# Two neighbouring chunks of an expert's weights in one 4-MB transfer, up to the 26th expert

## The chip, the core and the metric

The kernel runs on one NeuronCore of one Trainium2 chip. The metric is the device time of one execution, in microseconds (us); before the change the median of 3 runs is 3455.36 us (3453.45 to 3458.37).

## What is computed

Two transformer blocks on 256 tokens of width 1024, in float32. The first block is attention (dilated and sliding-window) and then a mixture of experts: every token goes to 4 of 32 experts, each a SwiGLU network with three 1024x1024 matrices. The second block modulates, mixes (in two layers: a chunked MLP, then gated linear attention) and runs PEER, a retrieval from a table of experts, twice. The change touches the loading of the experts' weights alone. Cut to what matters there:

```python
N_EXPERTS, TOP_K, D_FF, SWIGLU_LIMIT, SWIGLU_ALPHA = 32, 4, 1024, 7.0, 1.702
# for the tokens routed to expert e:
g = min(x @ w_gate[e] + b_gate[e], LIMIT)
u = clip(x @ w_up[e] + b_up[e], -LIMIT, LIMIT)
y += weight * (((u + 1) * g * sigmoid(ALPHA * g)) @ w_down[e] + b_down[e])
```

The weights of one expert are 12 MB, of all experts 384 MB, and each is read once from HBM.

## The kernel before, in words

**The ring.** All large weights of the front part of the kernel pass through a ring of six slots in SBUF, `m.ring` [128, 6, 4096] float32: 16 KB of each partition, 2 MB a slot. Class `Ring` (L137) holds a list of chunks, in the order in which they are used, each with its slot. SyncE (SP) issues their transfers in this order in `Ring.load` (L148 to L155; the `dma_start` is L154): for each chunk it waits until the chunk that had the slot before has been used (semaphore `chunk_used{slot}`), and issues one DMA of 2 MB with rows of 16 KB, whose completion adds 16 to `chunk_in{slot}`. The readers wait for that count in `Ring.wait` (L160) and give the slot back with `used` or `done` (L166, L169). As SP is in order, a chunk that can't be issued yet holds up all behind it.

**The order of the chunks** is written in `program` (L4236 to L4264). Forty chunks of the attention stage and of the modulation go first, then expert by expert `moe{e}.{c}`, c = 0 to 5: two chunks each of w_gate, w_up and w_down. In eight experts (`CONTEXT_AT`, L990: 3, 5, 8, 11, 15, 17, 23, 25) one more chunk stands ahead of c = 4, `context0` to `context7`: weights of the second block, which is computed for the context tokens beside the experts. Chunk number n lies in slot n % 6, up to the first chunk of expert 26 (`FIVE_FROM`); from there slots 1 to 5 go round. So the eight context chunks shift the experts' chunks by one slot each.

**One expert on TensorE** (`expert`, L1682). The chunks c = 0 to 3 are multiplied in `halves` (matmuls at L1662), one after the other, and each gives its slot back with its last matmul. Then come, without any chunk: the gathering of the tokens of a later expert (L1628), transposes (L1707, L1714), the scattering of the results of the expert before (L1653), and what `beside.upto(e)` has for this expert: where there is a context chunk, its products (`wide`, L1091, through the helper at L185), 32 matmuls in six of the eight cases. After these come c = 4 and 5. A context chunk is given back by ScalarE or VectorE once they have read its products (`ring.done`, L1184, L1216, L1304).

**Around it.** The host's `layout` (L4297) lays the experts' weights out as [32, 6, 128, 4096], so that a chunk is 128 rows of 16 KB, one behind the other in HBM. GpSimd starts the next stage, the gathers of PEER, after the last but one chunk of expert 31 has landed (L1562 and L1563). A second pass over the experts (`body`, L1577) runs only if an expert has more than 64 tokens.

Of the kernel before, what the change touches and what calls it, by code (L numbers as in the profile page):

```python
# [23 lines left out]
P = 128  # L24
D = 1024
KT = D // P
# [21 lines left out]
NE, TOPK, SLOTS = 32, 4, 64  # L48
PASSES = T // SLOTS
PER_EXPERT = 6  # L50
# [9 lines left out]
SLOT = KT * 512  # L60
NSLOT = 6


class Marks:


    def __init__(self, nc, ctx):
        self.nc, self.ctx, self.sems, self.n, self.spare = nc, ctx, {}, {}, []
# [68 lines left out]
class Ring:  # L137


    def __init__(self, marks, mem, chunks):  # L140
        self.marks, self.mem, self.chunks, self.sent = marks, mem, chunks, 0
        self.at, self.uses, self.nth = {}, [0] * NSLOT, []
        for n, (name, _, _, slot) in enumerate(chunks):
            self.at.setdefault(name, n)
            self.nth.append(self.uses[slot])
            self.uses[slot] += 1

    def load(self, sp, end):  # L148

        for n in range(self.sent, min(end, len(self.chunks))):  # L150
            _, src, size, slot = self.chunks[n]
            if self.nth[n]:
                sp.wait_ge(self.marks(f"chunk_used{slot}"), self.nth[n])
            sp.dma_start(self.mem[:, slot, 0:size], src).then_inc(self.marks(f"chunk_in{slot}"), 16)  # L154
        self.sent = max(self.sent, min(end, len(self.chunks)))  # L155

    def slot(self, name, i=0):
        return self.chunks[self.at[name] + i][3]
# [1 line left out]
    def wait(self, pe, name, i=0, k=KT):  # L160
        n = self.at[name] + i
        slot = self.chunks[n][3]
        pe.wait_ge(self.marks(f"chunk_in{slot}"), 16 * (self.nth[n] + 1))
        return self.mem[:, slot, :].rearrange("p (k j) -> p k j", k=k)

    def used(self, ins, name, i=0):  # L166
# [824 lines left out]
FIVE_FROM = 26  # L991


def first_weights(d):

    return [d["a_w_in"][i] for i in range(4)] + [d["a_w_out"][i] for i in range(2)] + [d["w_q"][0, i] for i in range(2)]
# [519 lines left out]
def moe(nc, d, m, M, banks, ring, mod, router):  # L1516
# [28 lines left out]
    def largest(eng):  # L1545

        eng.wait_ge(M("late_count"), 1)
        return eng.value_load(m.count[0:1, 0:1], min_val=0, max_val=T)

    def overflow(eng, count, body):  # L1550
        with eng.If(count > SLOTS):
            for p in more:
                body(p)

    with nc.Block() as block:

        @block.gpsimd
        def _(pool):
            for i in range(N_MOD - LATE_MODS, N_MOD):
                mod.store(pool, i)  # L1560
            pool.wait_ge(M("idx_ready"), 1)
            end = ring.at[f"moe{NE - 1}.{PER_EXPERT - 2}"]  # L1562
            pool.wait_ge(M(f"chunk_in{ring.chunks[end][3]}"), 16 * (ring.nth[end] + 1))  # L1563
            for n in range(EARLY):
                gather_rows(nc, pool, d, m, M, 0, n, 0, n)

        @block.sync
        def _(sp):
            context.begin(sp)
            for n in passed:  # L1570
                sp.sem_clear(M(n))
            count = largest(sp)
            for e in range(NE):
                ring.load(sp, ring.at[f"moe{e}.{PER_EXPERT - 1}"] + 1)
                context.sync(sp, e)

            def body(p):  # L1577
                if p == 1:
                    for s in (3, 4, 5):
                        ring.wait_empty(sp, s, last)  # L1580
                with sp.Fori(0, NE) as e:
                    for c in range(PER_EXPERT):

                        sp.wait_ge(M(f"more_used{(c + 3) % PER_EXPERT}"), e + ((p - 1) * NE + 1 + c // 3))
                        sp.dma_start(m.ring[:, 3 + c % 3, :], d["moe"][bass.ds(e, 1), c, :, :].rearrange("e p j -> (e p) j"))\
                            .then_inc(M(f"more_in{c}"), 16)
                if p == PASSES - 1:
                    for c in range(PER_EXPERT):
                        sp.wait_ge(M(f"more_used{c}"), (PASSES - 1) * NE + 1)

            overflow(sp, count, body)
            for s in (1, 3, 4, 5):
                ring.wait_empty(sp, s, last)
            Late.begin(sp, d, m, M)
            for n in range(2):
                side_load(sp, d, m, M, n)
# [430 lines left out]
def gather_rows(nc, pool, d, m, M, layer, n, pair, k):  # L2027
    pool.indirect_dma_start(row_buffer(m, n), None, d[f"uv{layer}"], bass.IndirectOffsetOnAxis(m.idx[:, pair % 2, k:k + 1], 0))\  # L2028
        .then_inc(M(f"uv_in{n % BUFS}"), 16)
# [493 lines left out]
def side_load(sp, d, m, M, n):  # L2523

    src = first_weights(d)
    if n >= 2:
        sp.wait_ge(M(f"side_used{n % 2}"), n // 2)
    sp.dma_start(m.ring[:, SIDE[n % 2], :], src[n]).then_inc(M(f"side_in{n % 2}"), 16)
# [1707 lines left out]
def program(nc, d, out):  # L4236
    with ExitStack() as ctx:
        m = Memory(nc, ctx)
        d = dict(d, mod=nc.dram_tensor("mod_rows", [2, 2, 6 * D], F32, kind="Internal").ap())
        M = Marks(nc, ctx)  # L4240
        banks = Banks(M)
        front, sent = [], 0
        for n in range(N_IN):
            front.append((f"w_in{n}", d["w_in"][n], SLOT))
            end = MODS_BEHIND[n]
            front += [(f"w_mod{u}", d["w_mod"][u], SLOT) for u in range(sent, end)]
            sent = end
        front += [("w_proj_a", d["w_proj_a"], 2 * D)]
        front += [("w_proj_b", d["w_proj_b"][n], SLOT) for n in range(2)]
        front += [("w_out", d["w_out"][n], SLOT) for n in range(2)]  # L4250
        front += [(f"w_mod{u}", d["w_mod"][u], SLOT) for u in range(4 * (N_MOD - LATE_MODS), 4 * N_MOD)]
        context = first_weights(d)
        for e in range(NE):
            for c in range(PER_EXPERT):
                if c == 4 and e in CONTEXT_AT:
                    front.append((f"context{CONTEXT_AT[e]}", context[CONTEXT_AT[e]], SLOT))
                front.append((f"moe{e}.{c}", d["moe"][e, c], SLOT))
        six = 1 + [name for name, _, _ in front].index(f"moe{FIVE_FROM}.0")
        chunks = [(*chunk, n % NSLOT) for n, chunk in enumerate(front[:six])]
        chunks += [(*chunk, 1 + n % (NSLOT - 1)) for n, chunk in enumerate(front[six:])]  # L4260
        chunks += [(f"b_in{n}", d["b_w_in"][n], SLOT, slot) for n, slot in ((0, 0), (1, 3), (3, 4), (4, 4), (5, 5))]
        chunks += [("b_w_out", d["b_w_out"][n], SLOT, n) for n in range(2)]
        chunks += [("w_q1", d["w_q"][1, n], SLOT, slot) for n, slot in enumerate((2, 5))]
        ring = Ring(M, m.ring, chunks)  # L4264
        mod = Modulation(nc, d, m, M, banks, ring)
        router = attention(nc, d, m, M, banks, ring, mod)
        moe(nc, d, m, M, banks, ring, mod, router)
        ending = peer(nc, d, m, M, banks, ring, 0, 0)
        gla(nc, d, m, M, banks, ring, ending, out)
# [27 lines left out]
def layout(i):  # L4297
# [3 lines left out]
    w_in = np.concatenate([qa, ka, pair_heads(qb, 1), kb, va, vb, ga, gb], axis=1)  # L4301

    moe = np.stack([i[n][0] for n in ("w_gate", "w_up", "w_down")], 1).reshape(NE, PER_EXPERT, KT // 2, P, D)
    moe = moe.transpose(0, 1, 3, 2, 4).reshape(NE, PER_EXPERT, P, SLOT)
    out = {
        "x": i["x"][0],
        "xT": i["x"][0].T.reshape(KT, P, T).transpose(1, 0, 2),
# [55 lines left out]
```

## Time and profile before

| | |
|---|---|
| median of 3 runs | 3455.36 us |
| the profiled execution: its own time | 3457.49 us |
| its span in the profile | 3455.7 us |
| TensorE busy | 3108.1 us (90%) |
| VectorE busy | 1946.3 us (56%) |
| mean transfer rate over the span | 396 GB/s |
| chunks of the experts | 192 transfers of 2 MB, median 20.2 us from issue to landing |
| the experts' stage | from about 290 us to 1306 us of the span |

How to read it: the profile is of one execution. Busy time is the union of an engine's instructions. A transfer's time from issue to landing includes its wait behind transfers issued before it, which run on the same 16 DMA engines; a long one is a queue ahead of it and not a slow transfer.

### The profile page before, as it was taken

To read this page: it belongs to the slowest core of one execution; us is meant where nothing else is said; L and a number is where in the kernel's file an instruction comes from. 1 tells how busy PE (TensorE), PEld (TensorE's weight loads), DVE (VectorE), ACT (ScalarE), POOL (GpSimd) and SP (SyncE) were. 2 spreads that over 40 slices of the span, in tenths; PEclk is the share of its full clock that TensorE was granted. 3 is DMA by queue.
4 is the path that set the end of the run, shared out by engine and by line. 5 is a ranking of instruction groups with operands and counts; after the bars stand their busy time and mean duration, and the time that the engine had idled before them with its cause. 6 is when DMAs were issued, how large, how long until landed. Compare 5 with 4: busy or idle time off the path is not lost. (4 is left out here: it accounts for less than half of the span.)

```text
span 3455.7 us, 33482 instructions
## 1 busy us (share of the span) xinstructions
PE 3108.1 (90%) x10964; PEld 1403.0 (41%) x10964; DVE 1946.3 (56%) x4286; ACT 1139.6 (33%) x3062; POOL 887.8 (26%) x802
## 2 busy tenths in 40 slices
PE   9999999999989987999989879889887998987777
PEld 7574333433434432443345323333332643432222
DVE  7765213222331236776776777667765478667665
ACT  1332111111111113444344544555343334444333
POOL 0000000000000003444444444445442034444442
PEclk9999999999999998999999999999999999999999
DMA  9838999999999999999999999999998479999997
GB/s 403 369 136 349 426 427 427 427 428 427 426 428 427 423 427 411 399 422 422 399 421 417 419 419 421 409 411 415 416 421 343 158 307 419 419 420 421 412 421 330
DMA packets 155956, 1366.85 MB, mean 396 GB/s; under 512 B 18461, under 2 KB 18973, under 8 KB 24450
## 3 DMA queue, kind: packets, MB, share of 16 engines
q0 software_dynamic: 111360, 805.46, 56.4%
q1 hardware_dynamic: 44418, 559.19, 38.8%
q8 instruction: 90, 1.47, 0.2%
q14 instruction: 88, 0.72, 0.1%
HBM read 1363.04 MB, written 1.15 MB: 395 GB/s over the span
## 5 line engine op out<-in xcount | busy, mean ns | idle before, releaser
L3541 PE MATMUL ps<-sb_arena,sb_diag 128*128 128x512 f32 x3072 | 1470.8, 618 | 259.5 <-ACT sb_diag L3520 257.4
L2028 POOL DMA_INDIRECT sb_arena<-in_uv,sb_idx x768 | 863.3, 1124 | 2150.6 <-PE ps L3541 1043.4
L3476 DVE SCALAR_TENSOR_TENSOR sb_arena<-sb_arena,sb_H 128x1024 f32<-128x1024 f32 x768 | 941.4, 1226 | 581.8 <-DMA sb_arena<-in_uv,sb_idx 398.0
L3541 PEld LDWEIGHTS ps<-sb_arena,sb_diag 128*128 128x128 f32 x3072 | 561.3, 193 | 1116.4 <-issue 557.2
L1662 PE MATMUL ps<-sb_ring,sb_arena 128*64 128x512 f32 x3072 | 679.2, 594 | 35.2 <-DMA sb_ring<-in_moe 35.1
L3509 ACT ACTIVATE sb_act<-sb_dots 128x1 f32<-128x1 f32 x768 | 154.8, 202 | 987.5 <-DVE sb_arena L3476 982.7
L1662 PEld LDWEIGHTS ps<-sb_ring,sb_arena 128*64 128x64 f32 x3072 | 215.5, 137 | 461.6 <-issue 387.6
L3520 ACT ACTIVATE sb_diag<-sb_consts,sb_act 128x128 f32<-128x128 f32 x768 | 308.4, 402 | 29.7 <-PE ps L3541 4.7
L3515 ACT ACTIVATE sb_act<-sb_act,sb_wts 128x1 f32<-128x1 f32 x768 | 226.2, 295 | 24.9
L1868 DVE CAST sb_arena<-sb_arena 128x512 bf16<-128x512 f32 x31 | 13.3, 427 | 291.5 <-ACT sb_arena L1802 291.5
L1894 DVE TENSOR_SCALAR sb_arena<-ps 128x512 f32<-128x512 f32 x32 | 22.1, 692 | 186.5 <-PE ps L1662 186.5
L185 PE MATMUL ps<-sb_ring,sb_arena 128*128 128x512 f32 x256 | 111.6, 593 | 3.0 <-DVE sb_arena L897 1.6
L1772 ACT ACTIVATE sb_arena<-ps 128x512 f32<-128x512 f32 x32 | 19.1, 597 | 255.7 <-PE ps L1628 255.7
L1883 DVE TENSOR_SCALAR sb_arena<-ps 128x512 f32<-128x512 f32 x32 | 22.1, 691 | 135.4 <-PE ps L1662 135.4
L1778 ACT ACTIVATE sb_arena<-sb_arena 128x512 f32<-128x512 f32 x32 | 20.2, 630 | 232.4 <-DVE sb_arena L1883 232.4
L1802 ACT ACTIVATE sb_arena<-ps,sb_arena 128x512 f32<-128x512 f32 x31 | 21.3, 687 | 219.0 <-PE ps L1662 219.0
L349 DVE SCALAR_TENSOR_TENSOR sb_arena<-sb_ring,sb_wts,sb_arena 128x2048 f32<-128x2048 f32 x38 | 87.5, 2348 | 1.4 <-DVE sb_arena L349 1.1
L2678 PE MATMUL ps<-sb_ring 128*128 128x512 f32 x192 | 86.4, 593 | 0.0
L185 PE MATMUL ps<-sb_arena,sb_ring 128*128 128x256 f32 x352 | 76.9, 379 | 0.6 <-issue 0.5
L185 PEld LDWEIGHTS ps<-sb_ring,sb_arena 128*128 128x128 f32 x256 | 47.9, 190 | 61.9 <-issue 58.0
L1628 PEld LDWEIGHTS ps<-sb_arena,sb_X 128*128 128x128 f32 x512 | 59.6, 191 | 27.1 <-issue 24.3
L185 PEld LDWEIGHTS ps<-sb_arena,sb_ring 128*128 128x128 f32 x352 | 66.5, 190 | 10.1 <-issue 1.2
(460 smaller groups left out, 2653.6 us busy)
## 6 DMA issues: line engine op xcount, KB each, us to landing
sb_ring<-in_moe SPq DMA_DIRECT2D x192, 2048.0 KB, 20.2
sb_ring<-in_w_mod SPq DMA_DIRECT2D x24, 2048.0 KB, 14.6
sb_ring<-in_w_in SPq DMA_DIRECT2D x10, 2048.0 KB, 15.0
sb_ring<-in_a_w_in SPq DMA_DIRECT2D x8, 2048.0 KB, 16.7
sb_ring<-in_w_q SPq DMA_DIRECT2D x6, 2048.0 KB, 13.1
sb_arena<-in_uv,sb_idx POOLq DMA_INDIRECT x768, 14.6
sb_ring<-in_b_w_in SPq DMA_DIRECT2D x6, 2048.0 KB, 8.4
sb_ring<-in_a_w_out SPq DMA_DIRECT2D x4, 2048.0 KB, 15.0
```

Of the source, the lines that this page charges most:

```text
L185: last = nc.tensor.matmul(out, lhs, rhs, start=i == 0, stop=i == len(pairs) - 1)
L349: ins = nc.vector.scalar_tensor_tensor(out=out, in0=w[:, k, :], scalar=scale, in1=out, op0=ALU.mult, op1=ALU.add)
L1628: last = nc.tensor.matmul(m.ps[:, 7, k * P:(k + 1) * P], m.X[:, t, c:c + P], x.both[:, t, :], start=t == 0, stop=t == TT - 1)
L1662: last = nc.tensor.matmul(m.ps[n * SLOTS:(n + 1) * SLOTS, bank, :], lhs(k + KT // 2 * (c % 2), n), w[:, k, n * 512:(n + 1) * 512], start=f ...
L1883: nc.vector.tensor_scalar(x.g, m.ps[:, 4, :], LIMIT, None, ALU.min).then_inc(M(name("g_ready", p)), 1)
L2028: pool.indirect_dma_start(row_buffer(m, n), None, d[f"uv{layer}"], bass.IndirectOffsetOnAxis(m.idx[:, pair % 2, k:k + 1], 0))\
L2678: last = nc.tensor.matmul(m.ps[:, where[0], :], lhs(k), w[:, k, :], start=k == 0, stop=k == KT - 1)
L3476: nc.vector.scalar_tensor_tensor(out=u, in0=u, scalar=1.0, in1=m.H[:, order[i], :], op0=ALU.mult, op1=ALU.mult, accum_out=m.dots[:, n_ % P ...
L3509: nc.scalar.activation(a, m.dots[:, n_ % PK:n_ % PK + 1], ACT.Gelu_apprx_tanh).then_inc(M("gelu_done"), 1)
L3515: nc.scalar.activation(a, a, ACT.Copy, scale=m.wts[:, pair % 2, k:k + 1]).then_inc(M("act_ready"), 1)
L3520: nc.scalar.activation(m.diag[n_ % DIAGS], m.const("ident"), ACT.Copy, scale=a).then_inc(M("diag_ready"), 1)
L3541: last = nc.tensor.matmul(out[h], m.diag[n_ % DIAGS], uv[b][:, D + h * 512:D + (h + 1) * 512], start=opens, stop=ends)
```

## The change

`layout` puts two neighbouring chunks side by side: [32, 3, 128, 2, 4096], so that a partition's rows of chunk c and c + 1 (c even) are 32 KB in one piece. `Ring.load` issues the two as one DMA of 4 MB into slots s and s + 1, if the second chunk's slot is the one behind the first's (`paired`); it first waits until both slots are free, and the one semaphore `chunk_in{s}` tells of the landing of both. This holds for the chunks of experts 0 to 25 with c = 0, 2, 4. Where the first lies in slot 5, and from expert 26 on, the chunks come singly as before, with rows of 16 KB, now 32 KB apart in HBM.

```diff
 class Ring:
-    def __init__(self, marks, mem, chunks):
+    def __init__(self, marks, mem, chunks, both):
...
+        self.both, self.landed, loads = both, [], [0] * NSLOT
...
+            if n and self.paired(n - 1):
+                self.landed.append(self.landed[-1])
+            else:
+                loads[slot] += 1
+                self.landed.append((slot, 16 * loads[slot]))
+    def paired(self, n):
+        return n + 1 < len(self.chunks) and self.chunks[n][0] in self.both and self.chunks[n + 1][3] == self.chunks[n][3] + 1
     def load(self, sp, end):
-        for n in range(self.sent, min(end, len(self.chunks))):
-            _, src, size, slot = self.chunks[n]
-            if self.nth[n]:
-                sp.wait_ge(self.marks(f"chunk_used{slot}"), self.nth[n])
-            sp.dma_start(self.mem[:, slot, 0:size], src).then_inc(self.marks(f"chunk_in{slot}"), 16)
-        self.sent = max(self.sent, min(end, len(self.chunks)))
+        end = min(end, len(self.chunks))
+        while self.sent < end:
+            n = self.sent
+            name, src, size, slot = self.chunks[n]
+            count = 2 if self.paired(n) else 1
+            for i in range(n, n + count):
+                if self.nth[i]:
+                    sp.wait_ge(self.marks(f"chunk_used{self.chunks[i][3]}"), self.nth[i])
+            if count == 2:
+                sp.dma_start(self.mem[:, slot:slot + 2, :], self.both[name]).then_inc(self.marks(f"chunk_in{slot}"), 16)
+            else:
+                sp.dma_start(self.mem[:, slot, 0:size], src).then_inc(self.marks(f"chunk_in{slot}"), 16)
+            self.sent = n + count
+    def wait_in(self, eng, n):
+        slot, count = self.landed[n]
+        eng.wait_ge(self.marks(f"chunk_in{slot}"), count)
...
-        pe.wait_ge(self.marks(f"chunk_in{slot}"), 16 * (self.nth[n] + 1))
+        self.wait_in(pe, n)
...
-                front.append((f"moe{e}.{c}", d["moe"][e, c], SLOT))
+                front.append((f"moe{e}.{c}", d["moe"][e, c // 2, :, c % 2, :], SLOT))
...
+        both = {f"moe{e}.{c}": d["moe"][e, c // 2] for e in range(FIVE_FROM) for c in range(0, PER_EXPERT, 2)}
+        ring = Ring(M, m.ring, chunks, both)
...
-    moe = moe.transpose(0, 1, 3, 2, 4).reshape(NE, PER_EXPERT, P, SLOT)
+    moe = moe.reshape(NE, PER_EXPERT // 2, 2, KT // 2, P, D).transpose(0, 1, 4, 2, 3, 5).reshape(NE, PER_EXPERT // 2, P, 2, SLOT)
```

GpSimd's wait at L1563 and the second pass's loads (L1585) are changed to match.

## Rows read from the trace of the kernel before

**Rows 1.** The page: the span, and the rate in 40 equal slices.
```profile
span 3455.7 us, 33482 instructions
...
GB/s 403 369 136 349 426 427 427 427 428 427 426 428 427 423 427 411 399 422 422 399 421 417 419 419 421 409 411 415 416 421 343 158 307 419 419 420 421 412 421 330
```

**Rows 2.** Busy time by stretch; the experts' first part and middle.
```profile
core 0: us, PE busy (x) PEld busy (x) DVE busy (x) ACT busy (x) POOL busy (x), PEclk, DMA share, GB/s
290.00:405.00 115.00, 110.90 (x618) 49.35 (x618) 33.62 (x90) 22.39 (x41) 4.12 (x8) 0.99 1.01 418
405.00:1140.00 735.00, 707.34 (x3472) 295.08 (x3474) 180.13 (x371) 99.54 (x179) 0.00 (x0) 1.00 1.01 427
```

**Rows 3.** SP's own waits, 340 to 1140 us: us in total, times, longest.
```profile
SPq L154 <- PE ps L1662: 593.3, 152, 9.7
```

**Rows 4.** The transfers of 420 to 1280 us: packets, queue, the experts' chunks.
```profile
DMA packets 25515, 366.95 MB, mean 427 GB/s; under 512 B 2826, under 2 KB 2826, under 8 KB 3210
...
sb_ring<-in_moe SPq DMA_DIRECT2D x165, 2048.0 KB, 20.6
```

**Rows 5.** Timeline of TensorE, expert 3: start, length, work, [idle before <-releaser].
```profile
405.85 3.65 PE L1662 MATMUL ps<-sb_ring,sb_arena 128*64 128x512 f32 x16 [0.90 <-DMA sb_ring<-in_moe]
410.74 3.65 PE L1662 MATMUL ps<-sb_ring,sb_arena 128*64 128x512 f32 x16 [1.24 <-DMA sb_ring<-in_moe]
...
424.12 2.05 PE L1628 MATMUL ps<-sb_arena,sb_X 128*128 128x128 f32 x16
...
428.21 13.90 PE L185 MATMUL ps<-sb_ring,sb_arena 128*128 128x512 f32 x32
442.04 7.09 PE L1662 MATMUL ps<-sb_ring,sb_arena 128*64 128x512 f32 x32
```

**Rows 6.** Timeline of GpSimd, the first gather of the stage behind the experts.
```profile
1297.58 1.02 POOL L2028 DMA_INDIRECT sb_arena<-in_uv,sb_idx  x1 [975.37 <-DMA sb_ring<-in_moe]
```

**Rows 7.** The transfers of 3050 to 3150 us, gathers with rows of 8 KB.
```profile
DMA packets 5781, 42.13 MB, mean 421 GB/s; under 512 B 640, under 2 KB 640, under 8 KB 640
...
q0 software_dynamic: 5776, 42.08, 101.2%
```

**Rows 8.** The transfers of 60 to 80 us: packets by size, and one of 768 KB.
```profile
DMA packets 817, 8.51 MB, mean 426 GB/s; under 512 B 218, under 2 KB 218, under 8 KB 346
...
sb_X<-in_dist SPq DMA_DIRECT2D x1, 768.0 KB, 14.6
```

**Rows 9.** Two transfers that were issued while the DMA engines were idle: KB, us to landing.
```profile
sb_ring<-in_w_proj_b SPq DMA_DIRECT2D x1, 2048.0 KB, 8.0
...
sb_ring<-in_w_out SPq DMA_DIRECT2D x1, 2048.0 KB, 7.6
```

**Rows 10.** The first chunk issued behind context0 to context5 each: us to landing.
```profile
sb_ring<-in_moe SPq DMA_DIRECT2D x1, 2048.0 KB, 12.5
...
sb_ring<-in_moe SPq DMA_DIRECT2D x1, 2048.0 KB, 11.8
...
sb_ring<-in_moe SPq DMA_DIRECT2D x1, 2048.0 KB, 11.9
...
sb_ring<-in_moe SPq DMA_DIRECT2D x1, 2048.0 KB, 14.0
...
sb_ring<-in_moe SPq DMA_DIRECT2D x1, 2048.0 KB, 15.4
...
sb_ring<-in_moe SPq DMA_DIRECT2D x1, 2048.0 KB, 10.9
```

**Rows 11.** The chunk before context5: issue and landing; TensorE when it has used it.
```profile
842.20 0.33 SPq L154 DMA_DIRECT2D sb_ring<-in_moe  x1
...
sb_ring<-in_moe SPq DMA_DIRECT2D x1, 2048.0 KB, 20.8
...
867.46 2.05 PE L1628 MATMUL ps<-sb_arena,sb_X 128*128 128x128 f32 x16
```

More of the change, by code:

```diff
@@ L1562, in _ @@
             end = ring.at[f"moe{NE - 1}.{PER_EXPERT - 2}"]
-            pool.wait_ge(M(f"chunk_in{ring.chunks[end][3]}"), 16 * (ring.nth[end] + 1))
+            ring.wait_in(pool, end)
             for n in range(EARLY):
@@ L1584, in body @@
                         sp.wait_ge(M(f"more_used{(c + 3) % PER_EXPERT}"), e + ((p - 1) * NE + 1 + c // 3))
-                        sp.dma_start(m.ring[:, 3 + c % 3, :], d["moe"][bass.ds(e, 1), c, :, :].rearrange("e p j -> (e p) j"))\
+                        sp.dma_start(m.ring[:, 3 + c % 3, :], d["moe"][bass.ds(e, 1), c // 2, :, c % 2, :].rearrange("e p j -> (e p) j"))\
                             .then_inc(M(f"more_in{c}"), 16)
@@ L4263, in program @@
         chunks += [("w_q1", d["w_q"][1, n], SLOT, slot) for n, slot in enumerate((2, 5))]
-        ring = Ring(M, m.ring, chunks)
+        both = {f"moe{e}.{c}": d["moe"][e, c // 2] for e in range(FIVE_FROM) for c in range(0, PER_EXPERT, 2)}
+        ring = Ring(M, m.ring, chunks, both)
         mod = Modulation(nc, d, m, M, banks, ring)
```

## The prediction

> **What bounds the kernel now.** I begin with the page's rate in slices and the busy time by stretch: through the experts' stage the transfers run at 426 to 428 GB/s without a gap, with the DMA share at 1.01 [rows 1, 2]. TensorE is busy there too (707 of 735 us, at a granted clock of 1.00), so the question is which of them waits. SP's waits say that its chunks wait for TensorE to free slots, 593 us of 800 [rows 3]; that looks like a stage bound by TensorE, but the list of transfers shows a median of 20.6 us from issue to landing [rows 4], where a transfer alone takes under 5. So a chunk stands behind three or four others: the DMA engines always have a queue, and SP's wait costs nothing as long as they do. The timeline of TensorE settles it: in expert 3 each chunk's 16 matmuls take 3.65 us and the next group begins 4.89 us after the last, released by the landing [rows 5]. The stage is bound by transfers, 4.9 us per 2 MB, and its end is the landing of the last chunks: the first gather of the next stage starts when `moe31.4` lands [rows 6]. What the DMA engines gain or lose between 290 and 1300 us therefore goes into the time one to one. The chain that ended last covers only a fifth of the span and none of this stage, so I don't use it.
>
> **How full the queue is, and where it is not.** With six slots, what keeps the queue filled is that a slot is refilled as soon as its chunk is used. In the timeline of expert 3 [rows 5] TensorE has used c = 3 at 424.1 us; then come gathers, transposes and the scatter (4 us), 13.9 us for context0, and only at 442.0 us c = 4. For 18 us no slot is given back. The queue lives from what was issued before, and the rows on the chunks issued just after such a hold [rows 10] show how far it drained: 10.9 to 12.5 us to landing in four of them (508.51 us: 11.8; 602.29 us: 11.9), 14.0 and 15.4 in two. For context6 (1068.04 us) the value is again 11.8, for context7 no pair follows.
>
> **The change, part by part.**
>
> *Number of pairs.* Experts 0 to 25 have 78 pairs of (c, c + 1). A first chunk in slot 5 can't be paired; counting slots with one shift for each context chunk, this meets nine of them (experts 4, 5, 8, 9, 10, 16, 17, 24, 25). 69 pairs are left, 138 of the 192 chunks.
>
> *What a pair saves.* Per engine a 2-MB chunk is 8 rows of 16 KB and one small packet that reports the landing, 4.89 us [rows 5]. A gather of 1 MB is 8 rows of 8 KB and one small packet, and runs at 421 GB/s [rows 7]: 2.49 us. If S is the time of 1 MB and F that of nine packets as such, F + 2S = 4.89 and F + S = 2.49: S is 2.40 and F 0.09 us. A pair as 8 rows of 32 KB needs F + 4S = 9.70 instead of 9.79: 0.09 us, over 69 pairs 6 us. Averages over whole stretches, instruction loads included (427 and 421 GB/s, rows 4 and 7), give F = 0.07 and 5 us. Whether the row becomes one packet is not shown for 32 KB; the nearest row is `dist`, 128 rows of 4 x 384 floats, which shows 128 packets between 2 and 8 KB (346 less 218) [rows 8], that is rows of 6 KB in one piece though the pattern has three dimensions. I take the 6 us; if the rows stay 16 KB, only the 69 small packets go (10 ns each, F over nine packets), 0.6 us. Both are the ends of this term.
>
> *What a pair delays at its issue.* SP waits for both slots. Mostly the queue covers it: the first chunk of a pair is issued 3.5 us (one chunk's matmuls) later, with over 15 us of queue ahead. But where the second slot is the one that the context chunk holds, the first can't be issued before the 18 us of hold either. In the kernel before, `moe4.2` is issued at 424 us and `moe4.3`, into context0's slot, at 442.89 us; after, both come at the later time. The same holds for contexts 1, 2, 3, 5 and 6: the chunk behind the hold is a c = 3 whose c = 2 is now tied to it. For context4 the two tied ones are `moe16.4` and `moe16.5` (828.03 us); context7's slot goes to a single chunk of expert 26. The transfer that used to bridge 4.9 us of the hold is missing, so the engines can run dry.
>
> *Price of running dry.* A 2-MB transfer issued to idle engines lands after 8.0 and 7.6 us [rows 9]: 7.8, of which 4.9 is data and 2.9 start and report. A pair then lands 2.9 + 9.8 = 12.7 us after its issue; if the engines had stayed busy it would land when its second chunk does now, I us after the same issue [rows 10]. The idle time is 12.7 - I: 0.2, 0.9, 0.8, -1.3, -2.7, 1.8 and 0.9 for contexts 0 to 6, negative where queue is left.
>
> *What a pair delays at its landing.* TensorE may start c = 2 only when c = 3 has landed as well. Where it waited for every landing [rows 5], c = 3 now starts one chunk's matmuls after its landing (half of 7.09 us less overlap: 3.45), and the context products, the freed slots and the tied pair all come 3.45 us later against the transfers. That adds to each idle time, less what TensorE was late already: nothing for contexts 0 to 2, 4 and 6. For context5, `moe17.3` landed at 842.20 + 20.8 = 863.0 and was done at 867.5 [rows 11], 1.0 us later than its 3.5 us of work need; for context3 the same reading gives 0.4. So: 3.65, 4.35, 4.25, 1.75, 0.75, 4.25, 4.35, together 23.35 us.
>
> *Start of the stage.* `moe0.2` and `moe0.3` go into slots 0 and 1; slot 1 comes free at 311.97 us, and the single chunk issued then lands after 10.9 us (as the last of [rows 10]). The pair lands after 12.6: 1.7 us lost. TensorE doesn't wait for landings there yet, but it waits for landings again from expert 3 on [rows 5].
>
> *Other.* SP's issues become 69 fewer, with nothing to gain behind them. The second pass isn't run. The wait of GpSimd counts the same landing. From expert 26 on the source rows lie 32 KB apart instead of 16; nothing is priced for that.
>
> **Sum:** 23.35 + 1.7 - 6 = 19 us slower. The profiled execution took 3457.5 us (span 3455.7), 2 us over the median; so about 3476.5 for it, and for the median 3455.4 + 19 = 3474.5 us.
>
> The Trainium skill ("SBUF — State Buffer", The DMA setup-cost knee) puts the fixed cost of a transfer at about 2 us. As the refill, in place of the 2.9 us of [rows 9], it would make eight idle times 0.9 us smaller: 12 us slower instead of 19. I stay with the row.
>
> **Rivals.**
> 1. *The rows stay at 16 KB.* For it: nothing shows a 32-KB packet. Then 25 - 0.6: 3480 us. Chance 0.10.
> 2. *The lag at the landing is made up* (an expert's six landings take 29.3 us, TensorE's six chunks 20.7 and the rest of [rows 5] some 4 to 5, which leaves it 3 us or more without context; and the work of other engines shrinks in its waits), so only the positive 12.7 - I count: 0.2 + 0.9 + 0.8 + 1.8 + 0.9 + 1.7 = 6.3, less 6: no change, 3456 us. Against it: in expert 3 TensorE waits for the landing of the very chunk before the hold. Chance 0.09.
> 3. *The other side: the queue never runs dry and the packets alone decide*, 3449.5 us. That needs the pair's issue at least 16.2 us ahead of its former landing (12.7 + 3.45); all seven are at 15.4 or below, five of them at 12.5 or below [rows 10]. Chance 0.05.
> 4. *Each of 69 transfers saved saves its fixed cost*, as a mechanism of this kernel 69 x 2.9 = 200 us, 3255 us. Against it: consecutive chunks land 4.89 us apart [rows 5], which leaves no 2.9 us between them; it lies under the transfer ahead. Chance 0.01. The Trainium skill's rule to coalesce into the largest transfer (same page and section) would, at its 2 us, give 138 us; by the row above the trace disagrees for a queued stream.
> 5. *TensorE becomes the bound in addition*, because its clock falls in waits longer than the 1.24 us seen at full clock; the first stretch had 0.99 instead of 1.00 [rows 2], and 1% of 735 us is 7 us more: 3482 us. Chance 0.05.
>
> **Numbers.** The forecast has 0.70. A measurement of this kernel can tell about 0.2% (7 us) from no change. Faster: rivals 3 and 4, 0.06. Same: rival 2 and the bottom of the forecast, 0.10. Slower: 0.84. The range reaches down to half the lag and the larger saving (25 - 12 - 7 = 6 us, 3461) and up to rival 1 with the lag uncut and some of rival 5 (3486).
>
> **What would show it.** Right: in the slices or short windows, dips in GB/s at some 445, 510, 605, 705, 890 and 1070 us (later ones shifted), 2 to 4 us each; pairs landing 12 to 13 us after issue there; TensorE's longest wait for a chunk in the stage above 2 us, in place of 1.24; half as many packets of larger size; the first gather near 1316 us. Wrong: 427 GB/s throughout and the first gather before 1297 us (rival 3), packets still of 16 KB (rival 1), or a rate above 430 GB/s between the dips, which would mean that size matters beyond F.

## The result, and the profile after

The changed kernel takes 3489.37 us, the median of four runs (3484.76 to 3490.68), against 3456.86 us of the kernel before beside it (3453.45 to 3459.29): a ratio of 1.0091 (95% interval 1.0080 to 1.0103), 32.5 us slower. The forecast was 19 us. The page and the first gather of the profiled execution (3490.31 us), answering to [rows 1] and [rows 6]:

```profile
span 3488.5 us, 33482 instructions
...
GB/s 405 360 135 353 421 368 427 396 418 423 408 431 406 413 426 418 396 422 422 391 421 418 422 418 420 409 412 414 421 420 362 143 305 421 417 421 418 419 421 328
...
q1 hardware_dynamic: 34482, 559.19, 38.3%
...
L1684 PE MATMUL ps<-sb_ring,sb_arena 128*64 128x512 f32 x3072 | 691.1, 604 | 53.0 <-DMA sb_ring<-in_moe 53.0
```

```profile
1329.84 1.02 POOL L2050 DMA_INDIRECT sb_arena<-in_uv,sb_idx  x1 [1007.50 <-DMA sb_ring<-in_moe]
```

The first gather starts at 1329.84 us, 32.3 later than before, and the span is 32.8 longer: the whole loss arises before it. TensorE's group of experts' matmuls waited 53.0 us for landings and took 604 ns a matmul; on the page of before it was 35.2 us and 594 ns. The queue's packets fell from 44418 to 34482. The lines of the code have moved by 22 (L1684 is L1662 of before). The stretches that answer to [rows 2] and the transfers that answer to [rows 4]:

```profile
core 0: us, PE busy (x) PEld busy (x) DVE busy (x) ACT busy (x) POOL busy (x), PEclk, DMA share, GB/s
290.00:405.00 115.00, 110.88 (x604) 50.29 (x604) 33.25 (x90) 21.95 (x40) 4.13 (x8) 0.96 0.99 405
405.00:1140.00 735.00, 687.07 (x3318) 278.94 (x3316) 178.00 (x366) 96.53 (x172) 0.00 (x0) 0.98 0.96 411
```

```profile
GB/s 423 338 420 434 271 438 428 425 433 287 432 435 431 380 421 432 438 424 429 416 412 432 338 433 437 437 419 434 437 424 425 334 438 436 359 429 418 430 428 425
DMA packets 16257, 353.92 MB, mean 412 GB/s; under 512 B 1808, under 2 KB 1808, under 8 KB 2192
...
sb_ring<-in_moe SPq DMA_DIRECT2D x58, 4096.0 KB, 20.4
sb_ring<-in_moe SPq DMA_DIRECT2D x46, 2048.0 KB, 16.5
```

In the second view a slice is 21.5 us. Six of them stand at 271 to 380 GB/s, where contexts 0, 1, 2, 3, 5 and 6 hold their slots, and 359 marks a seventh dip, behind context7. The 412 in the middle is context4. Elsewhere the rate is mostly 416 to 438. Packets fell from 25515 to 16257, so a row of 32 KB does go as one packet. Both engines lost: TensorE is busy 687 us of the 735 in place of 707, and its clock is 0.98.

The first hold, closely. Short windows, then SP's issue of the pair into context0's slot and its landing:

```profile
443.00:446.00 3.00, 3.00 (x8) 1.33 (x7) 0.00 (x0) 0.00 (x0) 0.00 (x0) 1.00 0.99 421
446.00:448.00 2.00, 2.00 (x6) 0.95 (x5) 0.00 (x0) 0.00 (x0) 0.00 (x0) 1.00 0.20 82
448.00:450.00 2.00, 2.00 (x7) 0.53 (x7) 0.00 (x0) 0.60 (x1) 0.00 (x0) 1.00 0.00 0
450.00:452.00 2.00, 2.00 (x12) 0.72 (x10) 0.00 (x0) 0.00 (x0) 0.00 (x0) 1.00 0.94 262
```

```profile
423.09 5.11 SPq L172 DMA_DIRECT2D sb_ring<-in_moe  x2
450.02 6.61 SPq L170 DMA_DIRECT2D sb_ring<-in_moe  x2
```

```profile
sb_ring<-in_moe SPq DMA_DIRECT2D x1, 4096.0 KB, 12.1
```

SP issues nothing between 427.9 us (the second of the first line's two) and 450.02 us, the engines move nothing from about 447 on, and the pair `moe4.2`/`moe4.3` lands 12.1 us after its issue. This is the mechanism of the prediction. What it did not have is seen in the timeline of TensorE at the chunks ahead of contexts 0 and 1:

```profile
414.47 8.58 PE L1684 MATMUL ps<-sb_ring,sb_arena 128*64 128x512 f32 x32 [6.59 <-DMA sb_ring<-in_moe]
424.18 7.09 PE L1684 MATMUL ps<-sb_ring,sb_arena 128*64 128x512 f32 x32 [1.13 <-DMA sb_ring<-in_moe]
...
494.16 9.69 PE L1684 MATMUL ps<-sb_ring,sb_arena 128*64 128x512 f32 x32 [5.27 <-DMA sb_ring<-in_moe]
503.77 2.05 PE L1650 MATMUL ps<-sb_arena,sb_X 128*128 128x128 f32 x16
```

Two chunks are 32 matmuls and take 7.09 us where nothing disturbs them. After a wait of 6.59 us they took 8.58, after one of 5.27 us 9.69. The second of these stands directly ahead of context1. The same ahead of contexts 2, 4 and 7:

```profile
594.57 8.78 PE L1684 MATMUL ps<-sb_ring,sb_arena 128*64 128x512 f32 x32 [2.63 <-DMA sb_ring<-in_moe]
...
821.12 7.09 PE L1684 MATMUL ps<-sb_ring,sb_arena 128*64 128x512 f32 x32 [2.63 <-DMA sb_ring<-in_moe]
...
1139.69 9.49 PE L1684 MATMUL ps<-sb_ring,sb_arena 128*64 128x512 f32 x32 [3.99 <-DMA sb_ring<-in_moe]
```

The windows around context1's, first of the kernel after, then of the kernel before:

```profile
485.00:490.00 5.00, 3.89 (x20) 1.02 (x14) 1.01 (x3) 0.28 (x1) 0.00 (x0) 1.00 0.99 426
490.00:495.00 5.00, 0.84 (x2) 0.29 (x4) 0.89 (x2) 0.34 (x1) 0.00 (x0) 0.76 0.94 400
495.00:500.00 5.00, 5.00 (x16) 1.52 (x14) 0.00 (x0) 0.00 (x0) 0.00 (x0) 0.56 1.02 436
500.00:505.00 5.00, 5.00 (x29) 2.21 (x26) 1.00 (x2) 0.00 (x0) 0.00 (x0) 1.00 0.98 419
```

```profile
490.00:495.00 5.00, 5.00 (x37) 3.34 (x37) 1.71 (x4) 2.04 (x5) 0.00 (x0) 1.00 1.01 429
495.00:500.00 5.00, 5.00 (x13) 2.25 (x12) 0.00 (x0) 0.81 (x1) 0.00 (x0) 1.00 1.00 426
```

The column before the DMA share is the granted clock. It is 0.76 in the window in which the wait ends and 0.56 in the next, so part of them ran at 1.2 instead of 2.4 GHz, and only 16 matmuls fall into the 5 us from 495 on, where 32 in 7.09 us are the full pace. In the kernel before the clock is 1.00 from 312 to 1306 us.

### The profile page after: what moved, and what is told of

It reads as the page before. It is cut to its first block and busy times, and to the rows that moved or that the text cites. A ratio compares the mean times of both kernels' runs of the same rounds, so it can differ in the third digit from the quotient of the medians.

```text
span 3488.5 us, 33482 instructions
## 1 busy us (share of the span) xinstructions
PE 3127.7 (90%) x10964; PEld 1413.9 (41%) x10964; DVE 1945.7 (56%) x4286; ACT 1139.7 (33%) x3062; POOL 891.9 (26%) x802
## 5 line engine op out<-in xcount | busy, mean ns | idle before, releaser
L1684 PE MATMUL ps<-sb_ring,sb_arena 128*64 128x512 f32 x3072 | 691.1, 604 | 53.0 <-DMA sb_ring<-in_moe 53.0
L1684 PEld LDWEIGHTS ps<-sb_ring,sb_arena 128*64 128x64 f32 x3072 | 219.3, 139 | 488.7 <-issue 408.1
L3542 ACT ACTIVATE sb_diag<-sb_consts,sb_act 128x128 f32<-128x128 f32 x768 | 308.4, 402 | 33.1 <-PE ps L3563 8.2
```

What stands on the lines that cost most here:

```text
L1684: last = nc.tensor.matmul(m.ps[n * SLOTS:(n + 1) * SLOTS, bank, :], lhs(k + KT // 2 * (c % 2), n), w[:, k, n * 512:(n + 1) * 512], start=f ...
L3542: nc.scalar.activation(m.diag[n_ % DIAGS], m.const("ident"), ACT.Copy, scale=a).then_inc(M("diag_ready"), 1)
```

## The experiments

All are edits of the kernel after. "Idle" is worked out from the DMA records of the profiled execution: the share of the 16 engines with no packet under way, summed from 290 us to the first gather.

| run | pairs | median us | before | ratio (95%) | idle us |
|---|---|---|---|---|---|
| a1 layout alone | 0 | 3457.09 | 3457.08 | 1.0000 (0.9990 to 1.0009) | 0.6 |
| a2 tie at the issue | 69 | 3467.77 | 3457.08 | 1.0032 (1.0020 to 1.0045) | 7.3 |
| a3 tie at the landing | 69 | 3459.83 | 3457.08 | 1.0012 (1.0002 to 1.0021) | 3.7 |
| a4 both, 2-MB transfers | 69 | 3490.15 | 3457.08 | 1.0101 (1.0084 to 1.0118) | 31.6 |
| b1 without the held pairs | 63 | 3466.01 | 3456.40 | 1.0027 (1.0018 to 1.0037) | 8.9 |
| b2 the held pairs alone | 6 | 3463.37 | 3456.40 | 1.0020 (1.0010 to 1.0029) | 4.9 |
| b3 these and the ones before the hold | 11 | 3487.48 | 3456.40 | 1.0095 (1.0078 to 1.0112) | 30.0 |
| b4 after, long waits filled | 69 | 3484.38 | 3456.40 | 1.0080 (1.0063 to 1.0096) | 28.3 |
| c1 chosen pairs | 49 | 3456.04 | 3456.40 | 0.9995 (0.9986 to 1.0004) | 2.4 |
| c2 as b3, waits filled | 11 | 3482.52 | 3456.40 | 1.0073 (1.0058 to 1.0088) | 27.1 |
| c3 experts 0 to 2 alone | 9 | 3458.57 | 3456.40 | 1.0006 (0.9996 to 1.0015) | 1.4 |

The kernel before has 0.6 us idle, the kernel after 33.5.

**The parts apart.** The change does three things besides its layout in memory: it ties two issues, it ties two landings, and it makes one transfer of two. The first run takes only the layout.

```
-        both = {f"moe{e}.{c}": d["moe"][e, c // 2] for e in range(FIVE_FROM) for c in range(0, PER_EXPERT, 2)}
+        both = {}
```

> Theory A (queue, lag and clock: the 32 us come from tying two chunks together at their issue and at their landing, and from TensorE's clock falling in the longer waits; neither layout nor packet size costs anything). Theory B (the transfers themselves became dearer: rows 32 KB apart, packets of 32 KB). Here the new layout stays, but every chunk comes singly, 128 rows of 16 KB that lie 32 KB apart. A: within 2 us of the kernel before, chunks land 4.89 us apart. B: a good part of the 32 us, chunks further apart than 4.89 us.

Measured: no difference (the interval allows 3 us either way). The rows that now lie 32 KB apart cost nothing that could be measured.

The second issues two 2-MB transfers where both slots are free, each with its own semaphore; a chunk is used as soon as it has landed.

```
-            if count == 2:
-                sp.dma_start(self.mem[:, slot:slot + 2, :], self.both[name]).then_inc(...)
+            for i in range(n, n + count):
+                _, src, size, slot = self.chunks[i]
+                sp.dma_start(self.mem[:, slot, 0:size], src).then_inc(...)
```

> Two 2-MB transfers of 16-KB rows per pair, each with its own semaphore, but SP issues the first only when both slots are free. TensorE starts on the first chunk as soon as that has landed. A: only the drained queue behind the context chunks costs, the positive values of 12.7 - I, without the lag of 3.45 us: 5 to 9 us slower than before; no wait of TensorE over 3 us before expert 4, no fall of its clock. A reading in which the tie at issue alone makes the loss: 25 to 38 us. B: no change.

The third issues chunk by chunk, as before the change, and lets TensorE wait for both landings of a pair.

```
+            count = 1
...
-        slot, count = self.landed[n]
-        eng.wait_ge(self.marks(f"chunk_in{slot}"), count)
+        for slot, count in self.landed[n:n + 2] if self.paired(n) else [self.landed[n]]:
+            eng.wait_ge(self.marks(f"chunk_in{slot}"), count)
```

> Every chunk is issued singly as soon as its slot is free, but TensorE waits for both of a pair before it starts on the first. A: the queue keeps its 4.9-us bridge through the hold, so TensorE's lag of 3.45 us finds queue left almost everywhere: 0 to 4 us slower, though TensorE waits longer (up to 6 us at expert 3) and its clock falls there. A reading in which the clock falls alone make the loss: 10 us or more.

The fourth has both edits.

> Both ties, still as two 2-MB transfers with 16-KB rows: the change without its packets. A: as slow as the changed kernel plus what 69 pairs save (0.08 us each, 5.5 us): 34 to 40 us slower than before, more than the two ties alone add up to. B: close to the kernel before, as the packets are the old ones.

Alone the tie at the issue costs 10.7 us, more than expected, and the tie at the landing 2.7; together 33.1, just below the 34 to 40 expected and as much as the kernel after. TensorE's waits for landings from 340 to 1140 us, in the runs a1, a2, a3 and a4 in this order (us in total, times, longest):

```profile
PE ps L1684 <- DMA sb_ring<-in_moe: 26.3, 24, 1.2
```

```profile
PE ps L1680 <- DMA sb_ring<-in_moe: 32.4, 28, 2.5
```

```profile
PE ps L1677 <- DMA sb_ring<-in_moe: 27.5, 13, 6.4
```

```profile
PE ps L1680 <- DMA sb_ring<-in_moe: 43.8, 20, 6.5
```

The tie at the landing makes the waits long (6.4 us), but with single issues a late release meets a queue that still has the chunk `moe4.2` and its like in it. The tie at the issue takes this chunk out of the queue, and alone it finds TensorE on time: ahead of contexts 0, 1, 2, 4 and 6 the last chunk is used as soon after its landing as in the kernel before. Only both together let the engines run dry by several us: each uses up the slack that the other would need. The idle time at contexts 0, 1, 2 and 5 is 1.2, 1.2, 1.2 and 2.1 us in a2, and 4.3, 7.0, 6.0 and 3.5 in a4. a4 also shows that the size of the transfer has next to no part in the loss.

**Which pairs.** A hold concerns two pairs: the one that goes into the context chunk's slot (the held pair, `moe4.2`) and the one that TensorE uses just ahead of the context products (`moe3.2`). In b1 the held pairs are issued singly.

```
-        return n + 1 < len(self.chunks) and self.chunks[n][0] in self.both and self.chunks[n + 1][3] == self.chunks[n][3] + 1
+        if not (n + 1 < len(self.chunks) and self.chunks[n][0] in self.both and self.chunks[n + 1][3] == self.chunks[n][3] + 1):
+            return False
+        return not any(c[0].startswith("context") for c in self.chunks[n - NSLOT:n + 2 - NSLOT])
```

> The changed kernel, but a pair is not made where one of its slots was held by a context chunk: six of the 69 pairs (moe4.2, 6.2, 9.2, 12.2, 18.2, 24.2) come as two single chunks. A (the loss sits at these six places): 0 to 6 us slower than before instead of 32, the loss at the start of the stage being what is left. A reading in which pairs cost everywhere by landing late: 63 of 69 of the loss stay, 25 us or more.

Most of the loss is gone, but 9.6 us stay, more than expected. The idle time of 8.9 us lies at the start (2.9 up to 405 us) and in many stretches of 0.1 to 0.8 us at and behind the holds. That a late release meets a queue there which is a little too short is how I read them; no run takes it apart.

In b2 only the six held pairs with c = 2 are left (`moe16.4` is not among them), in b3 five pairs ahead of a hold are added.

```
+TIED = [(4, 2), (6, 2), (9, 2), (12, 2), (18, 2), (24, 2)]
...
+        both = {f"moe{e}.{c}": d["moe"][e, c // 2] for e, c in TIED}
```

> Only these six pairs are made (4-MB transfers), all other chunks come singly. TensorE has no lag when it reaches the context work. A: the drained queue alone, 12.7 - I where positive, 4 us, to 9 us if a refill costs a us more than the 2.9 us I took. A reading in which the tie to the held slot is all: 25 us.

```
+TIED = [(4, 2), (6, 2), (9, 2), (12, 2), (18, 2), (24, 2), (3, 2), (5, 2), (8, 2), (11, 2), (23, 2)]
```

> The six, and the five pairs (c = 2, 3) just ahead of a context chunk (experts 3, 5, 8, 11, 23), 11 pairs in all. Now TensorE comes to the context work late by one chunk's matmuls, and by a fall of its clock after a wait of 4 to 6 us. A: 26 to 36 us slower, as much as the 69 pairs, and 20 us or more above b2. A reading without the lag: the same as b2 within 4 us.

Six pairs cost 7.0 us, eleven 31.1, all 69 some 33. The transfers of 420 to 1280 us in b3, and TensorE just ahead of context0:

```profile
GB/s 425 297 440 418 293 426 429 431 427 304 430 428 428 339 414 428 427 428 429 428 427 426 392 424 429 428 427 427 428 437 423 303 424 428 428 427 428 427 429 427
...
sb_ring<-in_moe SPq DMA_DIRECT2D x140, 2048.0 KB, 20.8
sb_ring<-in_moe SPq DMA_DIRECT2D x10, 4096.0 KB, 12.8
```

```profile
420.72 8.93 PE L1685 MATMUL ps<-sb_ring,sb_arena 128*64 128x512 f32 x32 [6.06 <-DMA sb_ring<-in_moe]
```

Five dips to 293 to 339 GB/s, one of 392 at context5, and about the 427 of [rows 4] nearly everywhere else. So eleven pairs reproduce the loss. The sum of the prediction, by its own terms, gives b2 the positive 12.7 - I and b3 the lag as well: 4.6 and 20 us less the packets. b2 is near that (4.3 us more idle time). b3 is 11 us above it, and the row says where: with only this pair tied the wait of 6.06 us stands directly ahead of the hold, and the two chunks take 8.93 us instead of 7.09. At contexts 0, 1, 2, 3 and 6 the lag (read as in the table of the next section) is 5.3, 5.3, 4.9, 6.0 and 5.2 us; at full clock it would be 3.4, at context3 3.1. Put into the prediction's sum for b3 in place of its own lags, the measured ones give 29.8 us, and the six holds have 30.0 us of idle time.

**The clock.** Two runs put work into TensorE's long waits: the two bias matmuls of an output bank, which write the same values again, repeated ahead of the chunk. In b4 that is done at twelve waits of the kernel after, in c2 at five of b3.

```
+FILL = {"3.0": 20, "5.2": 16, "7.2": 7, "8.2": 7, "10.2": 5, "11.2": 5, "13.2": 7, "15.2": 7, "19.2": 7, "20.2": 7, "22.2": 7, "25.2": 12}
...
+                    if p == 0:
+                        for n in [0, 1] * FILL.get(f"{e}.{c}", 0):
+                            nc.tensor.matmul(m.ps[n * SLOTS:(n + 1) * SLOTS, 4 + c // 2, :], x.select[0:96, :],
+                                             x.biases[0:96, c // 2, n * 512:(n + 1) * 512], ...)
```

> The changed kernel, with repeated bias matmuls (the same values written again to the bank that the next chunk adds to) in the twelve waits of TensorE that were over 2 us, so that it doesn't stand idle for longer than about a us. A: the clock doesn't fall between 405 and 1140 us, and where a fall lay ahead of a context chunk (experts 3, 5, 8, 25) its 1.5 to 2.6 us are regained: 6 to 10 us faster than the changed kernel, 22 to 27 us slower than before. A reading in which the falls of the clock are hidden by the waits: no difference from the changed kernel.

b4, the timeline of TensorE and the windows ahead of context1:

```profile
489.73 3.63 PE L1720 MATMUL ps<-sb_arena 96*64 96x512 bf16 x32
494.80 7.09 PE L1685 MATMUL ps<-sb_ring,sb_arena 128*64 128x512 f32 x32 [1.44 <-DMA sb_ring<-in_moe]
```

```profile
490.00:495.00 5.00, 3.56 (x34) 1.80 (x32) 1.89 (x4) 0.63 (x1) 0.00 (x0) 1.00 0.98 419
495.00:500.00 5.00, 5.00 (x25) 1.59 (x22) 0.00 (x0) 0.00 (x0) 0.00 (x0) 1.00 1.01 433
```

The wait is the same 5 us, 3.63 of them filled, and the clock stays at 1.00: the two chunks take 7.09 us instead of 9.69. The idle time at context1 is then 4.4 us, where the kernel after has 7.4 and the prediction 4.35. Over the seven contexts b4 has 25.5 us, the kernel after 28.8, the prediction 23.35. Not every place was cured: at `moe3.0` the 2.1 us left of the wait were still followed by 0.66 in the window of 415 to 420 us, and ahead of context6, where nothing was filled and the kernel after kept full pace, there is a new slow spell:

```profile
1067.67 8.53 PE L1685 MATMUL ps<-sb_ring,sb_arena 128*64 128x512 f32 x32 [2.62 <-DMA sb_ring<-in_moe]
```

In time b4 is 5.0 us below the kernel after, where 6 to 10 were expected. With four runs each the two intervals overlap, so the gain rests more on the traces (5.2 us less idle time) than on the times.

> b3 (11 pairs, 31 us slower than before) with repeated bias matmuls in the five long waits ahead of context chunks, so that TensorE's clock should not fall there. A: the lag of one chunk's matmuls and the drained queue stay, the falls (five of 6.83 us at half clock) go: 15 to 23 us slower than before, 8 to 15 us faster than b3. A reading in which the falls cost nothing: as b3. A reading in which the clock alone makes the lag: 7 us slower, as b2.

Here 5 us came back, where 8 to 15 were expected. The fill did not remove what it was to remove. The same place in c2, then the two chunks ahead of context1 in b3 and in c2:

```profile
490.00:495.00 5.00, 3.05 (x22) 1.27 (x20) 0.69 (x1) 0.00 (x0) 0.00 (x0) 0.97 0.97 413
495.00:500.00 5.00, 5.00 (x20) 1.47 (x18) 0.00 (x0) 0.00 (x0) 0.00 (x0) 0.69 1.01 429
```

```profile
492.40 8.93 PE L1685 MATMUL ps<-sb_ring,sb_arena 128*64 128x512 f32 x32 [5.13 <-DMA sb_ring<-in_moe]
```

```profile
493.42 8.79 PE L1686 MATMUL ps<-sb_ring,sb_arena 128*64 128x512 f32 x32 [1.95 <-DMA sb_ring<-in_moe]
```

28 filling matmuls left a wait of 1.95 us instead of 5.13, but the clock still fell, now while the two chunks ran, and they took 8.79 us in place of 8.93. It is alike at contexts 0 and 2; the lag is 5.1 us at all three, 4.65 at context3, and only at context6 is it back at 3.4. So c2 took away the fall at one of five places and part of another, 3 us by the lags and 2.9 us by the idle time, and it can't say what the clock costs in b3 as a whole. The lags can: they stand 9.8 us above those of full clock, a third of the idle time of b3. That is worked out from the trace and not shown by a run without the falls. In the kernel after it is 6.7 us (2.6, 1.7 and 2.4 at contexts 1, 2 and 7); b4 took these away and brought 1.4 at context6. So the fallen clock is a part of the loss, a fifth in the kernel after, and not the main one: b4 still loses 28 us.

**What the larger transfer gives.** c1 pairs only where the trace of the kernel after shows slack: 49 pairs, without the six held ones, without most of those just ahead of a hold (`moe3.2` and `moe11.2` stay pairs) and without most of those that let TensorE wait long (its longest wait is still 4.6 us).

```
+SINGLE = "0.0 0.2 1.0 1.4 4.2 4.4 5.2 6.2 6.4 8.2 9.2 12.2 12.4 14.2 15.0 15.2 18.2 23.2 24.2 25.2".split()
...
+        both = {... if f"{e}.{c}" not in SINGLE}
```

> The changed kernel with 49 of its 69 pairs: 20 come as single chunks, those into a slot that a context chunk held, those just ahead of a context chunk with TensorE on its heels, four at the start, and a few whose queue is short. A: no pair meets a drained queue and none makes TensorE late ahead of a hold, so only the packets are left: 49 x 0.08 = 4 us faster than before (0.1%), and not above it. A reading in which pairs have a cost of their own: slower than before by 5 us or more.

The loss is gone, but the expected 4 us aren't shown: 0.4 us, with an interval from 5 us faster to 1 us slower. Its transfers of 420 to 1280 us ran at 428 GB/s against 427:

```profile
DMA packets 19531, 368.09 MB, mean 428 GB/s; under 512 B 2167, under 2 KB 2167, under 8 KB 2551
```

Last, the start of the stage by itself:

```
+TIED = [(e, c) for e in range(3) for c in (0, 2, 4)]
```

> Only the nine pairs of experts 0 to 2. My forecast had 1.7 us for the start of the stage. A: 3 to 5 us slower than before, since the landings of b1 were 5 us late before context0 came: idle time at moe0.0 and moe0.2 and a queue drained again at moe1.4. A reading in which the start costs what was forecast: 1 to 2 us.

Measured 2.2 us, less than the 3 to 5 expected, with an interval from 1 us faster to 5 us slower: it holds the 1.7 us of the prediction and doesn't exclude none at all. The kernel after has 2.3 us of idle time up to 405 us.

## Why the prediction was right and wrong

**Right.** The stage is bound by transfers, and in the kernel after what the DMA engines lose shows one to one: 32.9 us more idle time, first gather 32.3 us later. (In a2 and a3 it is less clean: 6.7 and 3.1 us more idle time, the first gather 10.5 and 6.7 us later; the difference is open.) The tie takes a transfer out of the queue at the hold; the dips stand at contexts 0, 1, 2, 3, 5 and 6, context4 has almost none (0.8 us of idle time, forecast 0.75). 69 pairs run, a 32-KB row is one packet (rival 1 fails), and the rival of the other side, that the queue never runs dry, fails at each of the seven, if barely at context4. The price of a transfer to idle engines was right too: five of the six pairs issued to idle engines at the holds landed after 12.1 to 12.2 us, one after 13.5, against 12.7. For the five that is 2.4 to 2.5 us beyond 9.7 us of data. The Trainium skill ("SBUF — State Buffer", The DMA setup-cost knee) has a fixed cost of about 2 us there; these five rows lie between it and the 2.9 of [rows 9]. Its rule to coalesce into the largest transfer brought nothing that could be measured in a queued stream: with the harm of the ties taken away (c1) the ratio is 0.9995.

**Wrong: the step "What a pair delays at its landing".** It adds 3.45 us, one chunk's matmuls at full clock, to each idle time. That is the term that was mis-sized. The lag, read as the delay of the release of the last chunk ahead of the context products less the delay of its landing, both against the kernel before, and the idle time at each hold (the measure of the experiments), in us:

| context | 0 | 1 | 2 | 3 | 4 | 5 | 6 | sum | 7 |
|---|---|---|---|---|---|---|---|---|---|
| lag measured | 3.43 | 6.03 | 5.13 | 3.13 | 3.43 | 1.13 | 3.43 | | 4.88 |
| idle time, forecast | 3.65 | 4.35 | 4.25 | 1.75 | 0.75 | 4.25 | 4.35 | 23.35 | 0 |
| 12.7 - I with the measured lag | 3.63 | 6.93 | 5.93 | 1.83 | 0.73 | 2.93 | 4.33 | 26.3 | |
| idle time, after | 4.5 | 7.4 | 6.2 | 2.1 | 0.8 | 3.6 | 4.2 | 28.8 | 2.2 |
| idle time, b4 | 4.2 | 4.4 | 4.6 | 2.0 | 0.7 | 3.8 | 5.8 | 25.5 | 0.3 |

At contexts 1, 2 and 7 (waits of 5.3, 2.6 and 4.0 us directly ahead of the two chunks) the first chunk of 16 matmuls ran partly at 1.2 GHz and took 6.25, 5.35 and 6.05 us instead of 3.65, and the lag grew by as much. The length of the wait doesn't decide alone: at context4 the same 2.63 us as at context2 were followed by the full pace. With the clock held (b4) the idle time at context1 comes back to the forecast. The prediction had this only as rival 5, with 0.05, and priced it as 1% of TensorE's time rather than at the hold, the one place where TensorE's time counts. The information was there: a pair brings its landing 4.9 us later than a first chunk's, so a TensorE that waited 1.24 us [rows 5] would have to wait 6, as it does in b3. The rest of the difference, 2.5 us over the seven, is not in the lag; at context1 the pair landed after 13.5 us and not 12.7.

For context5 the step was wrong in another way. `moe17.2` lies in slot 5, one of the prediction's own nine, and comes singly in the changed kernel too; no pair lands directly ahead of that hold. The lag there was 1.1 us and not 2.45, and the forecast of 4.25 us for a measured 3.6 is nearer than its reasons.

**Wrong: context7 at nothing.** Its slot goes to a single chunk, so I counted no tie. But the lag at the landing of `moe25.3` delays the release all the same. That chunk's landing, before (issued at 1132.61 us) and after (1167.95 us):

```profile
sb_ring<-in_moe SPq DMA_DIRECT2D x1, 2048.0 KB, 11.3
```

```profile
sb_ring<-in_moe SPq DMA_DIRECT2D x1, 2048.0 KB, 8.6
```

By the prediction's own formula this is 7.8 + 3.45 - 11.3, just nothing; with what was measured, 8.6 + 4.9 - 11.3 = 2.2 us, and 2.2 us of idle time are seen. In b4, with the clock held ahead of context7, the lag is 2.5 us and the idle time 0.3. So this is the fallen clock again.

**Not shown: the 6 us of the packets.** A pair takes 9.71 us (the groups at 414.47 and 424.18 us above, both released by a landing) against 9.79 for two chunks before (the landings of [rows 5]'s kind are 4.895 us apart in the mean), which is 69 x 0.08 = 5.5 us of the engines' time, near the forecast. Yet a4, with the same ties and twice the transfers, loses 33.1 us where the kernel after loses 32.5, and c1 gains 0.4 us; neither interval excludes a few us. In the profiled executions the engines' busy time up to the gather (its start less 290 us and the idle time) is 1007.0 us before, 1006.3 after and 1010.6 in a4. The 4.3 us between the last two would fit the packets, but with 16-KB rows it is 1006.6 in a1, 1010.7 in a2 and 1010.6 in a3: it varies by as much without them. What lengthens it in those runs is open. Long gaps alone don't, as no hold of a3 lost more than 1.6 us. In the kernel after, one of the first two transfers behind the idle time of contexts 0, 2, 3, 5 and 6 lands 1.2 to 1.7 us later than its size explains (`moe4.5` 11.2 us behind `moe4.3`, not 9.7). Whether that is the cause is only argued; no run takes it apart.

Together: 19 us forecast, 5.4 more at the seven contexts, 2.2 at context7, 0.6 at the start (2.3 us of idle time for the 1.7 forecast), and up to 6 that the packets did not bring make 33, where 32.5 were measured. Rival 2, the lag made up, falls with b3, which differs from b2 only in the five pairs ahead of a hold and is 24 us slower. The range had "the lag uncut and some of rival 5" as its upper end at 3486; it should have had the full fallen clock at each hold.

## What to carry to other kernels

Merging two ring slots into one transfer ties two things, when both may be refilled and when either may be used, and each tie may cost little alone (10.7 and 2.7 us here) while both cost 33: look for the one slot that is held longest and for the wait directly ahead of it. A later landing that an engine "makes up" still changes how it runs: when a change stretches waits on TensorE, price the work just behind the wait at half clock wherever its end sets a release (here up to 2.6 us for a chunk of 3.65). And in a stream that is always queued, expect of a larger transfer no more than its packets' own time: 0.08 us for each pair here by the spacing of the landings, and not even that could be measured in the whole kernel.

## What the runs showed of the hardware that I had not expected

- In a dense stretch of float32 matmuls of the kernel before, TensorE's granted clock stayed at 1.00 across waits of up to 1.24 us. In the kernel after, waits of 2.63 (context2), 3.99, 5.27 and 6.59 us were followed by slow chunks, one of 2.63 us (context4) and one of 2.21 (context3) were not. From 495 to 500 us, behind the 5.27, 16 matmuls fall into the window, against 25 in b4, where the clock held.
- Filling a wait of 5 us with 32 short matmuls kept the clock at 1.00, with 1.44 us left open; 28 matmuls with 1.95 us left didn't. In c2 the fill ahead of context6 left 2.33 us and the two chunks took 7.09 us, at contexts 0 and 2 it left 2.19 and they took 8.78.
- A row of 32 KB, contiguous on both sides and written as a pattern with three dimensions, is one packet; two chunks in it take 9.71 us instead of 9.79. Its packet takes 1213 ns, that of a 16-KB row 611 (medians from 420 to 1140 us).
- Rows whose source lies 32 KB apart, in place of 16, run at the same rate (a1: 427 GB/s from 420 to 1280 us, as before).
